# The delta rule's grams of four heads are made inside the last in-projection panel

## The edit

The PE loop over the heads becomes a function `grams(first)` that makes two heads. It is called behind the second chunk of the last panel with heads 0 and 1, behind the third with heads 2 and 3, and in `middle` with heads 4 and 5. Heads 0 to 3 put their k by k products into halves of bank 1 of `aux` (`gram_low`), since bank 0 still holds the sums of the decay of the last heads. `gram_ready` goes up by two behind each pair of the first four heads. PE waits for `silu_done` and `ss_eps` ahead of head 0, and for `gram_masked` 2 ahead of head 2. On DVE `masked_gram` of two heads each stands at the end of `mixers(9, 1)` and `mixers(9, 2)` and is gone from `middle`, which begins with `first_inverse(0)` and heads 4 and 5. ACT's and POOL's programs are the same as before.

```diff
--- before.py
+++ after.py
@@ -287,6 +287,7 @@
         gU = blocks(CONV0 + 12, 12)
         gBm, gW1 = blocks(CONV0, 12), blocks(GR0, 12)
         gram = lambda h: wblocks(2 * h, 4)
+        gram_low = lambda h: aux[:, 1, h % 2 * S:(h % 2 + 1) * S] if h < 4 else aux[:, h % 2, S:2 * S]
         u_bank, carry_bank = acc[:, 1, :], aux[:, 0:2, :].rearrange("p b n -> p (b n)")
         norm_bank = lambda j: aux[:, 3, :] if j == 2 else acc[:, 1, j * PANEL:(j + 1) * PANEL]
         acc_bank = lambda i: acc[:, i // 2, (i % 2) * PANEL:(i % 2 + 1) * PANEL]
@@ -1191,6 +1192,16 @@
                           [lambda j: params[:, PR_GDN_CONV + 18 * j + n:PR_GDN_CONV + 18 * j + n + 1]],
                           [None], 4, begun=1).then_inc(conv_done, 1)
 
+            def masked_gram(h):
+                dve.wait_ge(gram_ready, h + 1)
+                dots = aux[:, 2 + h % 2, :].rearrange("p (a b) -> p a b", a=4)
+                chain.link(tt(gram(h)[:, 3, :], dots[:, 3, :], gram(h)[:, 1, :], ALU.mult))
+                tt(gram(h)[:, 0:3, :], dots[:, 0:3, :], gram(h)[:, 0:3, :], ALU.mult)
+                for t in range(NT):
+                    ins = stt(gB[:, 2 * h + t, :], gram_low(h)[:, t * P:(t + 1) * P],
+                              g_beta2[:, t, h:h + 1], gB[:, 2 * h + t, :], ALU.mult, ALU.mult)
+                ins.then_inc(gram_masked, 1)
+
             def mixers(p, c):
 
                 lru_a, m2, i_in, xc, gr = (tiles(t0, LRU_B) for t0 in (CONV0 + 12, XR0, CONV0 + 6, SPARE0, GR0))
@@ -1310,20 +1321,15 @@
                 if at == 22:
                     conv_qkv(3)
 
+                if p == N_IN2 - 1 and c in (1, 2):
+                    dve.wait_ge(decay_exp, c)
+                    masked_gram(2 * c - 2)
+                    masked_gram(2 * c - 1)
+
             def middle():
 
                 four = lambda v, g: v[:, 4 * g:4 * g + 4, :]
                 bank4 = lambda v: v.rearrange("p (a b) -> p a b", a=4)
-
-                def masked_gram(h):
-                    dve.wait_ge(gram_ready, h + 1)
-                    dots = aux[:, 2 + h % 2, :].rearrange("p (a b) -> p a b", a=4)
-                    chain.link(tt(gram(h)[:, 3, :], dots[:, 3, :], gram(h)[:, 1, :], ALU.mult))
-                    tt(gram(h)[:, 0:3, :], dots[:, 0:3, :], gram(h)[:, 0:3, :], ALU.mult)
-                    for t in range(NT):
-                        ins = stt(gB[:, 2 * h + t, :], aux[:, h % 2, S + t * P:S + (t + 1) * P],
-                                  g_beta2[:, t, h:h + 1], gB[:, 2 * h + t, :], ALU.mult, ALU.mult)
-                    ins.then_inc(gram_masked, 1)
 
                 def mask(g, level, done):
                     tt(four(gBm, g), four(gB, g), const(level).unsqueeze(1).broadcast_to([P, 4, P]), ALU.mult
@@ -1335,8 +1341,6 @@
                        ).then_inc(x_init, 1)
 
                 dve.wait_ge(decay_exp, 3)
-                for h in range(4):
-                    masked_gram(h)
                 first_inverse(0)
                 masked_gram(4)
                 masked_gram(5)
@@ -2062,22 +2066,37 @@
                                  start=True, stop=True)
                     ins.then_inc(decay_cum, 1)
 
-            def middle():
-
-                pe.wait_ge(silu_done, 3)
-                pe.wait_ge(decay_exp, 3)
-                for h in range(GDN_H):
+                if p == N_IN2 - 1 and c in (1, 2):
+                    if c == 1:
+                        pe.wait_ge(silu_done, 3)
+                        pe.wait_ge(ss_eps, 3)
+                    grams(2 * c - 2)
+
+            def grams(first):
+
+                for h in (first, first + 1):
                     q, k = proj[:, CONV0 + h, :], proj[:, CONV0 + 6 + h, :]
-                    if h >= 2:
+                    if h == 2:
+                        pe.wait_ge(gram_masked, 2)
+                    elif h >= 4:
                         pe.wait_ge(gram_masked, h - 1)
-                    low, high = aux[:, h % 2, :], aux[:, 2 + h % 2, :]
+                    low, high = gram_low(h), aux[:, 2 + h % 2, :]
                     for t in range(NT):
                         kt = k[:, t * P:(t + 1) * P]
-                        mm(low[:, S + t * P:S + (t + 1) * P], kt, kt, start=True, stop=True)
+                        mm(low[:, t * P:(t + 1) * P], kt, kt, start=True, stop=True)
 
                     mm(high[:, 0:S], k[:, 0:P], q, start=True, stop=True)
                     mm(high[:, S:S + P], k[:, P:S], q[:, P:S], start=True, stop=True)
-                    mm(high[:, S + P:2 * S], k[:, 0:P], k[:, P:S], start=True, stop=True).then_inc(gram_ready, 1)
+                    ins = mm(high[:, S + P:2 * S], k[:, 0:P], k[:, P:S], start=True, stop=True)
+                    if h >= 4:
+                        ins.then_inc(gram_ready, 1)
+                    elif h % 2 == 1:
+                        ins.then_inc(gram_ready, 2)
+
+            def middle():
+
+                pe.wait_ge(decay_exp, 3)
+                grams(4)
 
                 def turn_inverse(g):
                     pe.wait_ge(x_init, g + 1)
```

## The program it belongs to

```python
q = l2norm(heads(q)) * (Dh ** -0.5)          # 6 heads, 256 tokens, width 128
k = l2norm(heads(k))
decay = jnp.exp(jnp.where(causal, g[..., :, None] - g[..., None, :], -jnp.inf))
kk = jnp.einsum('bhncd,bhnsd->bhncs', k, k)
m = jnp.where(strict, beta[..., None] * kk * decay, 0.0) + jnp.eye(C)
wu = lax.linalg.triangular_solve(m, rhs, left_side=True, lower=True)
attn = jnp.einsum('bhncd,bhnsd->bhncs', q, k) * decay
```

## Where the time went without the edit

| | |
|---|---|
| median of 3 runs | 2097.57 us (2097.55 to 2097.59) |
| the profiled execution | 2097.69 us, of which the span is 2095.9 us |
| PE busy | 2081.6 us, 99% of the span |
| DVE busy | 1320.4 us, 63% |
| ACT busy | 964.7 us, 46% |
| POOL busy | 137.2 us, 7% |
| the last panel | 1115.20 to 1137.57 us of the span |
| the grams of six heads on PE | 1137.57 to 1146.45 us |
| start of round 1 of the inverse | 1157.65 us |

### Profiler output for the unedited kernel

The page is one execution under the profiler, slowest core; times in us unless marked ns, Lnnn a source line. Parts: engine busy times, 40 slices in busy tenths (PEclk is TensorE's granted clock), DMA queues, the critical chain, the costliest instruction groups (busy, mean ns, idle before and its releaser), DMA issues.

```text
span 2095.9 us, 28300 instructions
## 1 busy us (share of the span) xinstructions
PE 2081.6 (99%) x11365; PEld 1807.3 (86%) x11365; DVE 1320.4 (63%) x1395; ACT 964.7 (46%) x1010; POOL 137.2 (7%) x78
## 2 busy tenths in 40 slices
PE   9999999999999999999999999999999999999998
PEld 8888888888888888888888988888888888888887
DVE  6666656565556557567888655676547764467655
ACT  6444445444444446544767244455333443344433
POOL 0000000000011000020001300012100021000210
PEclk9999999999999999999999999999999999999999
DMA  9755555556655657555554046655565555556563
GB/s 343 240 181 181 181 169 190 190 181 189 188 180 181 190 178 248 182 161 167 175 181 141 21 161 201 194 188 183 199 195 187 186 195 186 197 185 197 181 201 121
DMA packets 318028, 387.35 MB, mean 185 GB/s; under 512 B 9354, under 2 KB 251483, under 8 KB 317659
## 3 DMA queue, kind: packets, MB, share of 16 engines
q1 hardware_dynamic: 309499, 373.93, 55.5%
q10 hardware_dynamic: 8416, 11.78, 1.6%
HBM read 383.58 MB, written 4.69 MB: 185 GB/s over the span
## 4 chain that ended last, share of the span: by engine, by line
PE 96%; DVE 2%; ACT 1%; issue 0%; DMA 0%; DVEq 0%; ACTq 0%
PE acc L1757 39%; PE acc L1767 20%; PE acc L1817 8%; PE acc L1812 8%; PE acc L1813 8%; PE acc L1730 2%; PE acc L1729 2%; PE acc L1734 2%; PE aux L1919 1%; PE aux L1945 1%; PE aux L1930 1%; PE aux L2136 1%; PE aux L2096 1%; PE aux L1845 1%; PE acc L1835 0%
## 5 line engine op out<-in xcount | busy, mean ns | idle before, releaser
L933 DVE TENSOR_TENSOR w_lo<-raw,w_hi 128x2048 fp32r<-128x2048 f32 x343 | 796.1, 2321 | 541.6 <-ACT w_hi L449 541.5
L449 ACT ACTIVATE w_hi<-raw 128x2048 fp32r<-128x2048 f32 (+2 forms) x351 | 663.3, 1890 | 674.9 <-PE acc L1767 313.5
L1757 PE MATMUL acc<-act_x,w_hi 128*128 128x512 f32 x2112 | 510.9, 394 | 0.3 <-ACT w_hi L449 0.3
L1757 PEld LDWEIGHTS acc<-act_x,w_hi 128*128 128x128 f32 x2112 | 390.1, 188 | 77.4 <-issue 0.4
L1757 PE MATMUL acc<-ff_x,w_hi 128*128 128x512 f32 x1536 | 366.6, 391 | 0.0
L1757 PEld LDWEIGHTS acc<-ff_x,w_hi 128*128 128x128 f32 x1536 | 282.4, 188 | 54.7
L1767 PEld LDWEIGHTS acc<-act_x,w_lo 128*128 128x128 f32 x2112 | 270.6, 191 | 10.1
L1767 PE MATMUL acc<-act_x,w_lo 128*128 128x256 f32 x2112 | 274.7, 283 | 0.0
L1767 PEld LDWEIGHTS acc<-ff_x,w_lo 128*128 128x128 f32 x1536 | 196.9, 191 | 7.5
L1767 PE MATMUL acc<-ff_x,w_lo 128*128 128x256 f32 x1536 | 199.4, 283 | 0.0
L1812 PE MATMUL acc<-w_hi,act_x 128*128 128x512 f32 x464 | 181.0, 390 | 0.8 <-DVE act_x L1414 0.8
(11 more groups left out here) (320 smaller groups left out, 1813.8 us busy)
## 6 DMA issues: line engine op xcount, KB each, us to landing
raw<-in_ffn_up SPq DMA_DIRECT2D x96, 1024.0 KB, 5.1
raw<-in_w_in_c SPq DMA_DIRECT2D x64, 1024.0 KB, 5.6
raw<-in_w_in_ab SPq DMA_DIRECT2D x49, 1024.0 KB, 5.0
raw<-in_ffn_down SPq DMA_DIRECT2D x48, 1024.0 KB, 5.0
raw<-in_w_in SPq DMA_DIRECT2D x40, 1024.0 KB, 5.2
raw<-in_w_out_ab SPq DMA_DIRECT2D x16, 1024.0 KB, 5.1
raw<-in_w_out_c SPq DMA_DIRECT2D x16, 1024.0 KB, 5.2
raw<-in_w_out SPq DMA_DIRECT2D x16, 1024.0 KB, 5.1
```

The source lines that it names most:

```text
L449: copy = lambda out, in_, **k: nc.scalar.activation(out, in_, ACT.Copy, **k)
L933: tt(w_lo[:, c % 2], raw[:, c], w_hi[:, c % 2].bitcast(F32), ALU.subtract).then_inc(lo_ready, 1)
L1757: mm(out(j), wide(w_hi[:, c % 2])[:, k, j * P:(j + 1) * P], x[:, 8 * r + k, :, :].rearrange("p a s -> p (a s)"), start=(r == 0 and k == 0) ...
```

## A guess before measuring

The prediction took PE, busy 99% of the span, as the bound. Round 1 begins 2.9 us later, its first product loses 0.1 less: 2.8 us on 2097.57 gives 2100.4 us, range 2098.2 to 2102.6.

## On the chip

The edit hardly moved the run time (+0.2%).

The changed kernel takes 2101.72 us (median of 17 runs, 2101.12 to 2103.96) against 2097.66 us (17 runs, 2097.53 to 2098.44): +4.06 us, a ratio of 1.002 with a 95% interval of 1.0013 to 1.0027. No run of one kernel lies among the other's, and the interval leaves out 1, so the kernel is slower, by an amount that stays just inside the 0.2% (4.2 us) that the forecast called no change. The forecast was 2100.4 us: the sign is right, and 1.3 us are missing. Its profiled execution took 2102.36 us with a span of 2100.5 us.

A forecast was written before the change was run, and what follows sets the result against it.

The forecast's parts named there:

- The panel: Last in-projection panel: 5.28 us of moved grams, 0.2 for leaving and rejoining, 2.1 waiting for DVE's masking; end at 1145.15.
- One bound: Upper bound on PE's new wait in the panel: up to 3.1 us, put at 2101.7 us for the kernel.
- forecast case: New waits in the panel and ahead of the first product: 2100.4 us (2099.2 to 2101.7), chance 0.60.
- ACT's block: ACT's queue behind the panel ends 6.87 us after it; PE idles some 3.7 us ahead of the first product.
- The last masking: DVE's last masking behind the panel ends at 1149.45, against 1148.19 before.
- What is given back: Behind the first product, the shift shrinks from 4.26 us to 2.9 at round 1, 2.8 in all.
- third rival: TensorE's clock falls in the 3.7 us wait ahead of the first product: 2102.4 us; 0.20 together with another slow outcome.
- another slow outcome: The 4.3 us shift at the first product is not given back: 2101.9 us; shares the third rival's 0.20.
- the granted clock is 1.00 throughout: Sign in the changed kernel's trace for the forecast case; a clock below that would mean the third rival.
- The rule that I named: TensorE's low clock level is the default and only activity releases it; by it alone, the third rival's price is due.
- rival 1: No stall in the panel, only ACT is late ahead of the first product: +0.8 us, 2098.4 us; chance 0.10.
- rival 2: PE's waits behind the panel really go, ACT's block hides: -0.8 us, 2096.8 us; chance 0.10 with its faster tail.

The follow-up runs named there:

- e2_mask: The changed kernel with DVE's masking of heads 0 and 1 ahead of the split of the fourth chunk: 2099.39 us.
- e3_both: The changed kernel with the edits of e1_act and e2_mask together: 2096.60 us, ratio 0.9995.
- e1_act: The changed kernel with ACT's silu of the last two value tiles moved into the panel and its two act_x copies behind round 1: 2099.18 us.
- e11_ctl: The kernel before the change, with only the ACT edit of e1_act: 2097.60 us against 2097.59.
- e7_fill2: The kernel of e5_fill with three more idle products in PE's wait in the panel, ahead of head 2: 2100.36 us.
- e5_fill: The changed kernel with six unused products on PE behind the first value transpositions, where it waits ahead of the first product: 2100.53 us.
- e8_again: The changed kernel itself, unaltered, measured again in 8 runs: 2103.17 us.
- e6_pair: The changed kernel with only heads 0 and 1 made and masked in the panel, heads 2 and 3 behind it as before: 2098.50 us.
- e9_each: The kernel of e6_pair with heads 2 and 3 signalling gram_ready singly and using the low banks of the kernel before: 2097.20 us.
- e4_best: The kernel of e3_both with DVE making the second group's first inverse and its mask ahead of the masking of heads 4 and 5: 2098.53 us.
- e10_order: The kernel of e3_both with DVE making the third group's mask and first inverse ahead of the second group's next-level mask: 2096.67 us.

## Afterwards

### Why the prediction held, and where it was short

- **The panel** (5.28 + 0.2 + 2.1 us): right. Its end came at 1145.07, forecast 1145.15. PE resumed at 1137.36 - 0.61 = 1136.75 (1136.76); the trace calls the wait 1.92 us (2.02), since it counts from the modelled end of the matmul before. e2_mask took it away alone. The 0.2 us for leaving and rejoining the panel was too much: without the stall both times together cost 0.03 (e3_both). One bound was added up wrongly: a stall of 3.1 us gives 2101.4 us and not 2101.7, so the 2101.72 measured lies above the forecast case and only within the range.
- **ACT's block** (6.87 us behind the panel's end): right. It ended 6.85 us behind it (1150.12 + 2.41 - 1145.68), and the wait was 3.71 us (3.7). e1_act and e11_ctl show it from both sides.
- **The last masking** at 1149.45: right, 1149.93 - 0.61 = 1149.32.
- **What is given back** (4.26 at the first product, 2.8 at round 1): right without the clock, as e7_fill2 shows (2100.36 us with the clock up, against the forecast of 2100.4; its gap ahead of the third transposition is 0.30 us, forecast 0.45, and the 0.25 ahead of round 1 is gone). e5_fill's lower group, 2100.2 to 2100.5, fits too, but has no profile. It was wrong in the changed kernel itself: the third transposition came at 1156.08 instead of 1154.9, round 1 at 1161.77 instead of 1160.55. 4.12 less 0.10 is 4.0 us, and the medians differ by 4.06.
- **The step that failed** is the choice between forecast case and third rival. I read that the clock fell 4.1 us behind the last matmul, called that near the new wait of 3.7, and still gave the rival, with another slow outcome, only 0.20, though no row showed the clock staying up through such a wait; "the granted clock is 1.00 throughout" was my sign of being right, and it did not come. It fell 3.3 us behind the end of the last value transposition (1149.37 to about 1152.7). One row of a fall gives no lower bound. The rule that I named from the Trainium skill, "TensorE: Matmul & The Clock Gate", Part 1, spoke for the rival. The traces agree with it: of the profiles with the 3.7 us wait unfilled, all three have the low clock behind it, and in all three it came back while PE was at work. The rival's price was too high: 2.0 us by estimate, 1.2 measured (the medians of changed kernel and e5_fill, and 1156.08 against 1154.9). The clock was low for 3.4 us and not for 4.1; the first 0.4 of them fell into the wait itself, which leaves 3.0 at half speed, or 1.5 us; and with the clock up PE would have waited 0.30 us for ACT ahead of the third transposition (e5_fill), which the slow stretch swallowed: 1.2. The other half of that rival, that the shift isn't given back, did not happen.
- **The rivals 1 and 2** came out as kernels rather than as outcomes. e2_mask is rival 1 with the clock's fall: 0.8 + 1.3 = 2.1 forecast, 1.7 measured. e3_both is rival 2: 2096.8 forecast, 2096.60 measured.
- **Not seen at all**: that the 1.9 us wait in the panel can let the clock fall too. It makes the changed kernel's upper group, going by e8_again's profile, which is of that group.
- **Luck**: which group prevails decides whether the range was met. The first 17 runs give 2101.72 us, inside 2098.2 to 2102.6; the repeat of the same kernel gives 2103.17, outside it and 5.5 us above before (0.26%). Of all 25 runs 15 are of the lower group and 10 of the upper.

### What to carry to other kernels

Moving work ahead of a point moves everything that waits for that point: the block of ACT behind the panel had 2.66 us of slack only because the moved grams covered it, so count for each engine what it still has queued between the new point and its next delivery, not just what the moved steps wait for. A new wait of TensorE of the lengths met here (1.9 us with a fall in two of four profiles, 3.7 us with one in three of three) is to be priced with the clock at its low level, as a likely case and not as a tail; where PE is busy behind the wait, that was 1.7 us, and where it waits for others anyway, 1.2. If a kernel's runs fall into groups, compare group with group, and look which one the profile belongs to, before a median is explained. And a signal that is given for two at once is free where the receiver is late, and costs the length of one (1.3 us here) where it stands ready.

### What the runs showed of the hardware

- The granted clock fell at or behind waits of TensorE of 3.7 us in all three profiles that have one unfilled: 0.4 and 0.1 us before PE restarted in the changed kernel and in e2_mask, 1.1 us after it in e8_again. It fell behind a wait of 1.9 us in two of four (0.9 us after the restart in e5_fill, 1.4 in e8_again; not in the changed kernel's first profile nor in e1_act's). Waits of 1.5 us in before, e1_act, e3_both, e6_pair and e9_each show no fall. The 2.95 us wait of e4_best's profile left it at 1.00 too, but seven of that kernel's other runs took 1.3 us longer. So the length of a wait alone doesn't decide; what else does was not settled.
- Each of these low stretches lasted about 3.4 us: 1152.7 to 1156.1 in the changed kernel, 1150.3 to 1153.7 in e2_mask, 1137.5 to 1140.9 in e5_fill, 1138.0 to 1141.4 and 1155.0 to 1158.5 in e8_again.
- Transpositions of 128 columns behind a fall started 0.21 us apart instead of 0.11 (4 in 0.86 us against 4 in 0.44).
- Keeping TensorE busy with six products of no use made the kernel 1.2 us faster by the medians, 1.05 by the lower groups.
- A DVE instruction with two inputs in SBUF beside a POOL mask took some 1.1 us longer: 1.76 instead of 0.68 us (before, e3_both, e4_best), two masks 2.36 instead of 1.29 (e10_order).
